# Choice and gather of layer 1's own experts in one stage, its choice in four parts, on 8 cores of Trainium2

## The chip, the cores and the metric

The kernel runs on the 8 cores of one Trainium2 chip. Cores 0 to 4 hold the 256 latent tokens, cores 5 to 7 the 128 context tokens. No core waits for another. The metric is device microseconds of the slowest core; before the change the median of three runs was 1988.25 us (1980.65 to 1992.01).

## What is computed

Two trunk layers and a final norm. Each layer: modulated norm, one wide projection, three mixers (differential attention, retention, neighbourhood attention with a relative bias), a gated merge, then a second norm and a retrieval of experts. The retrieval is what the change is about:

```python
def one(xt):
    q = (xt @ wq).reshape(t, PEER_HEADS, 2, PEER_DKEY // 2)      # 8 heads, two halves of 128
    s1 = einsum('thd,nd->thn', q[:, :, 0], subkeys[0]); s2 = einsum('thd,nd->thn', q[:, :, 1], subkeys[1])
    v1, i1 = top_k(s1, 16); v2, i2 = top_k(s2, 16)
    cand = (v1[..., :, None] + v2[..., None, :]).reshape(t, PEER_HEADS, 256)
    sc, pos = top_k(cand, 16)
    ids = take_along_axis(i1 * 128 + i2 (all pairs), pos)        # one of 16384 experts
    g = softmax(sc)
    a = gelu(einsum('thkd,td->thk', u_tab[ids], xt))
    return einsum('thk,thkd->td', g * a, v_tab[ids])
```

A token has 8 heads x 16 = 128 slots, each with a row of 1024 floats (4 KB) of both tables.

## The kernel before

The stages of `program` run one after another: a stage is a block with one list of instructions per engine (`block.sync` is SP, `block.scalar` ScalarE, `block.vector` VectorE, `block.tensor` TensorE, `block.gpsimd` GpSimd). The order on an engine is written by hand, engines meet by semaphores (`wait_ge`, `then_inc`), and the next stage begins when all engines are through. At its end SP clears the stage's semaphores one by one.

**Layer 0** computes all 256 tokens on every core. Its projection (`project`) takes 20 weight units of 1 MB: SP loads a unit, ScalarE writes its high part (`high_unit`, L244), VectorE the rest (`low_unit`, L254), TensorE does 24 matmuls. SP also loads modulation rows (`late_rows`, 512 KB) between the units, and VectorE adds them up. GpSimd first issues `expand_biases` (L358), 16 transfers from DRAM to DRAM of 64 KB in rows of 64 floats, and later turns the rotary columns. The biases are read when attention begins. Layer 0's experts are dense: `spread_gates` builds a table of gates in two halves of 128 tokens, SP stores the first in four quarters (L2221), waits for all four, then issues the first expert rows (20 `load_u`, L2390, 5 `load_v`, L2395) and 8 loads of gates (L2381) into the place from which the quarters were stored, then the first quarter of the second half. `experts` follows.

**Layer 1** computes only the core's own tokens, up to T_OWN = 52. The stage `own_key_scores` makes queries in four chunks of 2 heads (eight weight units of 1 MB), VectorE picks the best 16 keys per head and half (`best(c)`, L2093 to L2105), adds pairs and picks 16 of them (`choice.sums`, L1643 to L1655), and after four heads decides (`choice.decide` L1720 to L1745, `second_keys` L1693, `finish` L1701 to L1706, `number` L2111). There are two decisions; the splits of three units and the second keys of the first decision are GpSimd's. After the first decision TensorE turns the slots so that they lie along partitions, ScalarE copies them (`expert_ids`), and GpSimd issues six pairs of gathers (L1964 for u, L1968 for v). A gather fetches 128 rows for 2 tokens x 64 slots, 512 KB from each table; there are 2 x 26 = 52. The seventh waits for the next stage.

That is `gather_experts`. Per gather: TensorE spreads the tokens' rows over 128 partitions (four matmuls, L2660 and L2662), VectorE multiplies with the u rows and sums (L2640), ScalarE applies gelu (L2622), VectorE weighs (L2631), TensorE adds up the v rows (two matmuls in fp32, shown as four, L2675). A ring of six buffers holds u rows, another six v rows; GpSimd asks for u(q) when product q - 6 is done, for v(q) when sum q - 6 is done. `final` norms and stores.

## Time and profile before

| | us |
|---|---|
| median of 3 runs | 1988.25 (1980.65 to 1992.01) |
| the profiled execution, its own time | 1985.61 |
| span of its slowest core, core 5 | 1984.1 |
| spans of the other cores | 1953.7 to 1975.6 |
| key stage of layer 1 on core 5 (1718 to 1801) | 83 |
| gather stage on core 5 (1801 to 1975) | 174 |

The profile comes from one execution, on its slowest core; times are us from the span's start. Busy over the span: TensorE 1692.0 (85%), VectorE 1367.1 (69%), ScalarE 797.8 (40%), GpSimd 343.0 (17%). PE is TensorE, PEld its weight loads, DVE VectorE, ACT ScalarE, POOL GpSimd, SPq SP's DMA issues. In a timeline, a bracket at the end of a row gives the idle time before it and who ended it. The granted clock (PEclk) is a share of TensorE's 2.4 GHz; 0.50 is its 1.2 GHz level.

### The profile page before, as it was taken

How to read it: one execution, taken by the hardware profiler on the slowest of the kernel's cores; microseconds unless marked ns; L12 is line 12 of the kernel's file. 1: busy time of each engine (PE TensorE's matmuls, PEld its weight loads, DVE VectorE, ACT ScalarE, POOL GpSimd, SP SyncE). 2: the span in 40 equal slices, each digit the busy share in tenths (PEclk: the TensorE clock that was granted, in tenths of full speed). 3: DMA queues.
4: the chain of work that ended last, by engine and by line, in shares of the span. 5: the costliest groups of instructions: out<-in, count | busy, mean ns of one | idle time of the engine just before them, and what ended most of it. 6: DMA issues, size and time to landing. Idle time of an engine off the chain costs nothing. (4 is left out here: it accounts for less than half of the span.)

```text
span 1984.1 us, 24862 instructions; the slowest of 8 cores (1953.7 to 1984.1 us)
## 1 busy us (share of the span) xinstructions
PE 1692.0 (85%) x8893; PEld 1368.2 (69%) x8893; DVE 1367.1 (69%) x2319; ACT 797.8 (40%) x1203; POOL 343.0 (17%) x298
## 2 busy tenths in 40 slices
PE   2699868987888599999999999999979669646897
PEld 2577656777647589999999999999767556432332
DVE  5485765765989677777878787878455557694444
ACT  1222634324128455455454454454243456420001
POOL 0370020004238200000000000000032110144552
PEclk7888768998899799999999999999889869877999
DMA  9893355874342999999999999998175149517996
GB/s 267 198 266 110 93 182 157 266 210 94 103 150 62 254 244 259 242 237 235 239 236 213 232 219 231 227 226 200 42 226 180 49 154 306 191 40 247 313 305 212
DMA packets 264411, 392.74 MB, mean 198 GB/s; under 512 B 23937, under 2 KB 173729, under 8 KB 264161
## 3 DMA queue, kind: packets, MB, share of 16 engines
q1 hardware_dynamic: 215249, 319.27, 62.3%
q0 software_dynamic: 16400, 56.16, 9.0%
q10 hardware_dynamic: 32640, 15.74, 4.4%
q8 instruction: 71, 1.16, 0.3%
q14 instruction: 51, 0.42, 0.1%
HBM read 371.43 MB, written 21.71 MB: 198 GB/s over the span
## 5 line engine op out<-in xcount | busy, mean ns | idle before, releaser
L230 PE MATMUL ps_act<-h_hi,u_hi 128*128 128x256 f32 x1024 | 292.2, 285 | 21.3 <-DVE u_lo L2513 21.3
L231 PE MATMUL ps_act<-h_lo,u_hi 128*128 128x256 f32 x1024 | 292.2, 285 | 0.0
L232 PE MATMUL ps_act<-h_hi,u_lo 128*128 128x256 f32 x1024 | 292.1, 285 | 0.0
L244 ACT ACTIVATE w_high<-w_raw 128x2048 fp32r<-128x2048 f32 x93 | 178.6, 1922 | 253.3 <-PE proj_acc L232 112.0
L254 DVE TENSOR_TENSOR w_low<-w_raw,w_high 128x2048 fp32r<-128x2048 f32 x86 | 205.0, 2388 | 88.6 <-ACT w_high L244 55.8
L254 POOL TENSOR_TENSOR w_low<-w_raw,w_high 128x2048 fp32r<-128x2048 f32 x7 | 33.7, 4816 | 1145.1 <-ACT w_high L244 1145.0
L230 PEld LDWEIGHTS ps_act<-h_hi,u_hi 128*128 128x128 f32 x1024 | 198.8, 194 | 26.7 <-DVE u_lo L2513 21.9
L2532 DVE TENSOR_TENSOR v_lo<-gates_tile,v_hi 128x1024 fp32r<-128x1024 f32 x128 | 156.9, 1225 | 73.0 <-ACT v_hi L2493 72.5
L231 PEld LDWEIGHTS ps_act<-h_lo,u_hi 128*128 128x128 f32 x1024 | 198.8, 194 | 4.8
L230 PE MATMUL expert_acc<-v_hi,w_hi 128*128 128x512 f32 x512 | 200.9, 392 | 0.2 <-DVE v_lo L2532 0.2
L231 PE MATMUL expert_acc<-v_lo,w_hi 128*128 128x512 f32 x512 | 200.7, 392 | 0.0
L232 PE MATMUL expert_acc<-v_hi,w_lo 128*128 128x512 f32 x512 | 199.2, 389 | 0.0
L232 PEld LDWEIGHTS ps_act<-h_hi,u_lo 128*128 128x128 f32 x1024 | 198.7, 194 | 0.0
L2508 DVE STREAM_TRANSPOSE gates_tile<-gates_tile 128x1024 f32<-128x1024 f32 x128 | 158.3, 1238 | 14.8 <-PEq L2256 14.8
L2513 DVE TENSOR_TENSOR u_lo<-gates_tile,u_hi 128x1024 fp32r<-128x1024 f32 x128 | 156.4, 1223 | 1.3 <-ACT u_hi L2470 1.0
L230 PE MATMUL proj_acc<-w_high,h_hi 128*128 128x512 f32 x296 | 123.4, 417 | 36.0 <-PEq L430 20.6
L2470 ACT ACTIVATE u_hi<-gates_tile 128x1024 fp32r<-128x1024 f32 x128 | 134.9, 1054 | 12.8 <-DVE gates_tile L2508 12.7
L2493 ACT ACTIVATE v_hi<-gates_tile 128x1024 fp32r<-128x1024 f32 x128 | 135.7, 1060 | 2.6 <-issue 0.6
L2640 DVE CUSTOM_DVE_ANT_0 products<-w_raw,ps_token 128x1024 f32<-128x1024 f32 x52 | 63.5, 1222 | 100.6 <-PE ps_token L2662 64.2
L2485 ACT ACTIVATE w_hi<-gates_tile 128x256 fp32r<-128x256 f32 x128 | 53.6, 419 | 194.6 <-PE expert_acc L232 179.8
L232 PE MATMUL proj_acc<-w_high,h_lo 128*128 128x512 f32 x296 | 122.4, 414 | 0.0
L231 PE MATMUL proj_acc<-w_low,h_hi 128*128 128x512 f32 x296 | 122.0, 412 | 0.0
(384 smaller groups left out, 3401.3 us busy)
## 6 DMA issues: line engine op xcount, KB each, us to landing
w_raw<-w_in_in SPq DMA_DIRECT2D x64, 1024.0 KB, 9.7
gates_tile<-peer_u_in SPq DMA_DIRECT2D x512, 128.0 KB, 7.9
gates_tile<-peer_v_in SPq DMA_DIRECT2D x128, 512.0 KB, 9.9
w_raw<-w_mod_in SPq DMA_DIRECT2D x32, 512.0 KB, 5.4
gates_tile<-gate_scratch ACTq DMA_DIRECT2D x120, 128.0 KB, 9.1
w_raw<-w_branch_in SPq DMA_DIRECT2D x12, 1024.0 KB, 6.8
proj<-w_mod_in SPq DMA_DIRECT2D x16, 512.0 KB, 8.1
late_rows<-w_mod_in SPq DMA_DIRECT2D x16, 512.0 KB, 10.9
```

The costliest lines, as they stand in the source:

```text
L230: pe.matmul(out, ah, bh, start=first, stop=False, skip_group_check=True)
L231: pe.matmul(out, ah, bl, start=False, stop=False, skip_group_check=True)
L232: return pe.matmul(out, al, bh, start=False, stop=last, skip_group_check=True)
L244: act.activation(b.whi[:, n % b.spl, :], b.wraw[:, raw, :], ACT.Copy).then_inc(high, 1)
L254: dve.tensor_tensor(b.wlo[:, n % b.low_spl, :], b.wraw[:, (n + first) % RAW, :], b.whi[:, n % b.spl, :].bitcast(F32), ALU.subtract).then_i ...
L2470: act.activation(uhi[:, e % 2, :], u_t[:, e % 2, :], ACT.Copy).then_inc(u_high, 1)
L2485: act.activation(whi[:, e % 2, :], wt[:, e % 2, :], ACT.Copy).then_inc(w_high, 1)
L2493: act.activation(vhi[:, e % 2, :], v[:, e % ROW_RING, :], ACT.Copy).then_inc(v_high, 1)
L2508: dve.transpose(u_t[:, e % 2, :].rearrange("p (k m c) -> p m k c", m=4, c=32), u[:, e % ROW_RING, :].rearrange("p (m k c) -> p m k c", m=4 ...
L2513: dve.tensor_tensor(ulo[:, e % 2, :], u_t[:, e % 2, :], uhi[:, e % 2, :].bitcast(F32), ALU.subtract)\
L2532: dve.tensor_tensor(vlo[:, e % 2, :], v[:, e % ROW_RING, :], vhi[:, e % 2, :].bitcast(F32), ALU.subtract).then_inc(v_low, 1)
L2640: dve.tensor_tensor_reduce(prod[:, :], b.u_ring[slot], xb[:, q % 2].rearrange("p c n -> p (c n)"), 1.0, 0.0, ALU.mult, ALU.add, accum_out= ...
```

## The change

- **One stage, `own_key_experts`**, in place of `own_key_scores` and `gather_experts`. The choice is made in four decisions of two heads (DECISIONS), a gather is for 4 tokens x 32 slots (TOGETHER, PART), still 128 rows and still 52 gathers (4 x 13). The first decision comes right after the first chunk of queries, ahead of the splits of units 4 to 7 and of the other three `best`. All splits and second keys are VectorE's. GpSimd only issues gathers.
- **Rings of 12**: the buffers of before and 12 more over the place of the split weights. Gather 2 waits until all splits are done, gather 6 until all weight matmuls are. Weights are written into 4 windows instead of 6.
- VectorE's products (`meet`) and TensorE's sums (`add_up`) of gathers 0 to 20 stand between the pieces of decisions 1 to 3 by the table BESIDE; gathers 21 to 51 follow them.
- **Biases by ScalarE** in layer 0: one of the 16 transfers behind each of `high_unit` 1 to 16 of the projection, instead of all on GpSimd's queue at the stage's start.
- **First rows by quarter**: in `spread_gates` SP waits for the store of quarter q alone before it loads the rows that overwrite it. Quarter 0 frees u 0 to 3; quarter 1 u 4 and v 0 to 2; quarter 2 v 3, v 4 and the gates.

```diff
 FIRST_RING = 6
 
 
-def expand_biases(eng, b, a, l):
+BIASES = H * LAT // GRID_W
+
+
+def expand_biases(eng, b, a, l, wanted=range(BIASES)):
 
 
     for r in range(LAT // GRID_W):
         for h in range(H):
+            if r * H + h not in wanted:
+                continue
             table = a["na_pad"][l, h, 7 - r:11 - r, :]
...
-                if l == 0:
-                    expand_biases(pool, b, a, l)
                 done, place = 0, 0
...
                 for n in range(NORM_AHEAD, 2 * N):
                     high_unit(act, b, landed, multiplied, high, n)
+                    if l == 0 and n <= BIASES:
+                        expand_biases(act, b, a, l, [n - 1])
...
-PAIRS = T_OWN // 2
-HALVES = 2
-HALF = SLOTS // HALVES
-GATHERS = HALVES * PAIRS
-GATHER_RING = 6
+TOGETHER = 4
+GROUPS = T_OWN // TOGETHER
+DECISIONS = 4
+PART = SLOTS // DECISIONS
+GATHERS = DECISIONS * GROUPS
+GATHER_RING = 12
+WINDOWS = 4
 WINDOW = 64
+BESIDE = ((0, 0, 3), (3, 3, 3), (3, 3, 3))
 
 
 @contextmanager
 def gather_buffers(nc, b):
 
-    free = [b.wraw[:, i // 2, i % 2 * D:i % 2 * D + D] for i in range(2 * RAW)]
...
+def gather_rings(b):
+
+    free = [b.x[:, 0, :], b.x[:, 1, :], b.gate[0][:, 0, :], b.gate[0][:, 1, :]]
+    free += [b.wraw[:, i // 2, i % 2 * D:i % 2 * D + D] for i in range(2 * RAW)]
+    free += [b.over_split[:, i, :] for i in range(12)]
+    return free[0::2], free[1::2]
...
+                def keep_part(i):
+
+                    act.wait_ge(numbered, i + 1)
+                    for k, src in enumerate((choice.out[:, 0, 0, part(i)], choice.ids[:, part(i)])):
+                        last = act.activation(many[:, i % 2, k, :, :], src.unsqueeze(1).to_broadcast([P, TOGETHER, PART]),
+                                              ACT.Copy)
+                    last.then_inc(many_kept, 1)
+                    act.wait_ge(part_turned, i + 1)
+                    for k, (kept, done) in enumerate(((b.ids, ids_in), (b.part_gates, gates_in))):
+                        for r in range(TOGETHER):
+                            rows = slice(PART * r, PART * r + PART)
+                            first = (i % 2) * 256 + (1 - k) * P
+                            src = tp[rows, first:first + P].rearrange("p (t n) -> p t n", n=TOGETHER)[:, 0:GROUPS, r]
+                            last = act.activation(kept[rows, i, :], src, ACT.Copy)
+                        last.then_inc(done, 1)
+
+                def gelu(n):
+                    act.wait_ge(dotted, n + 1)
+                    act.activation(act_out[:, n:n + 1], dots[:, n:n + 1], ACT.Gelu_apprx_tanh).then_inc(gelu_done, 1)
+
+                for n in (1, 2, 3):
                     high_unit(act, b, landed, multiplied, high, n)
...
+                keep(0)
+                act.wait_ge(k_turned, 1)
+                act.activation(skt[:, :, :].rearrange("p s n -> p (s n)"), tp[:, 0:256], ACT.Copy).then_inc(k_copied, 1)
+                keep_turned(0)
+                high_unit(act, b, landed, multiplied, high, 4)
+                keep(1)
+                keep_turned(1)
+                high_unit(act, b, landed, multiplied, high, 5)
+                choice.exponentials(act, 0)
+                high_unit(act, b, landed, multiplied, high, 6)
+                keep_part(0)
+                high_unit(act, b, landed, multiplied, high, 7)
+                for c in (2, 3):
                     keep(c)
...
+                for i in range(1, DECISIONS):
+                    for n in gathers(i, 0):
+                        gelu(n)
+                    choice.exponentials(act, i)
+                    for n in gathers(i, 1):
+                        gelu(n)
+                    keep_part(i)
+                    for n in gathers(i, 2):
+                        gelu(n)
+                for n in LATER:
+                    gelu(n)
...
+                def weigh(n):
+
+                    dve.wait_ge(gelu_done, n + 1)
+                    dve.wait_ge(gates_in, n // GROUPS + 1)
+                    if n >= WINDOWS:
+                        dve.wait_ge(summed, n - WINDOWS + 1)
+                    dve.tensor_scalar(b.window[:, n % WINDOWS, W - 1:W - 1 + TOGETHER], b.member[:, :], act_out[:, n:n + 1],
+                                      gates[:, n:n + 1], ALU.mult, ALU.mult).then_inc(weighed, 1)
+
+                def meet(those):
+
+                    for n in those:
+                        dve.wait_ge(spread, n + 1)
+                        dve.wait_ge(u_in[n % GATHER_RING], 16 * (n // GATHER_RING + 1))
+                        if n:
+                            dve.wait_ge(dotted, n)
+                        dve.tensor_tensor_reduce(prod[:, :], u_ring[n % GATHER_RING],
+                                                 xb[n % 2][:, :, :].rearrange("p c n -> p (c n)"), 1.0, 0.0, ALU.mult,
+                                                 ALU.add, accum_out=dots[:, n:n + 1]).then_inc(dotted, 1)
+                        if n > those[0]:
+                            weigh(n - 1)
+                    if len(those):
+                        weigh(those[-1])
+
+                dve.memset(b.member[:, :], 0.0).then_inc(cleared, 1)
...
+                best(0)
+                choice.sums(dve, b, link, 0, PER // 2)
+                choice.decide(dve, b, link, 0)
+                choice.second_keys(dve, 0)
+                choice.finish(dve, link, 0)
+                number(0)
+                for n in (4, 5, 6, 7):
+                    low_unit(dve, b, high, multiplied, split, n, ahead=NORM_AHEAD)
...
+                for c in (1, 2, 3):
                     best(c)
-                    for n in range(2 * c + 4, min(2 * c + 6, 2 * N)):
-                        if n not in by_pool:
-                            low_unit(dve, b, high, multiplied, split, n, ahead=NORM_AHEAD)
-                    choice.sums(dve, b, link, PER // 2 * c, PER // 2)
-                    if c == per_decision - 1:
-                        choice.decide(dve, b, link, 0)
-                    if c == per_decision:
-                        choice.finish(dve, link, 0)
-                        number(0)
-                choice.decide(dve, b, link, 1)
-                choice.second_keys(dve, 1)
-                choice.finish(dve, link, 1)
-                number(1)
+                for i in range(1, DECISIONS):
+                    choice.sums(dve, b, link, PER // 2 * i, PER // 2)
+                    meet(gathers(i, 0))
+                    choice.decide(dve, b, link, i)
+                    choice.second_keys(dve, i)
+                    meet(gathers(i, 1))
+                    choice.finish(dve, link, i)
+                    number(i)
+                    meet(gathers(i, 2))
+                meet(LATER)
+                dve.wait_ge(summed, GATHERS)
+                dve.wait_ge(dotted, GATHERS)
...
+                def spread_group(n):
+
+                    if n >= 2:
+                        pe.wait_ge(dotted, n - 1)
+                    pick = b.pick[:, n % GROUPS, :, :].rearrange("p h n -> p (h n)")
+                    for c in range(2):
+                        cs = slice(c * 512, c * 512 + 512)
+                        pe.matmul(xb[n % 2][:, c, :], pick, b.rows_hi[:, cs], start=True, stop=False, skip_group_check=True)
+                        last = pe.matmul(xb[n % 2][:, c, :], pick, b.rows_lo[:, cs], start=False, stop=True,
+                                         skip_group_check=True)
+                    last.then_inc(spread, 1)
+
+                def add_up(those):
+
+                    for n in those:
+                        if n + 2 < GATHERS:
+                            spread_group(n + 2)
+                        slot, t = n % GATHER_RING, TOGETHER * (n % GROUPS)
+                        pe.wait_ge(weighed, n + 1)
+                        pe.wait_ge(v_in[slot], 16 * (n // GATHER_RING + 1))
+                        for c in range(2):
+                            last = pe.matmul(acc[0:W, c, :], b.window[:, n % WINDOWS, W - 1 - t:2 * W - 1 - t],
+                                             v_ring[slot][:, c * 512:c * 512 + 512], start=(n == 0),
+                                             stop=(n == GATHERS - 1), skip_group_check=True)
+                        last.then_inc(summed, 1)
...
+                pe.wait_ge(rows_kept, 2)
+                pe.wait_ge(qt_kept, N)
+                pe.wait_ge(prepared, 2 + TOGETHER)
+                spread_group(0)
+                pe.wait_ge(picked, N)
+                spread_group(1)
+                for i in range(1, DECISIONS):
+                    add_up(gathers(i, 0))
+                    add_up(gathers(i, 1))
+                    turn_part(i)
+                    add_up(gathers(i, 2))
+                add_up(LATER)
+
...
+            @block.gpsimd
+            def _(pool):
+                for n in range(GATHERS):
+                    slot = n % GATHER_RING
+                    index = bass.IndirectOffsetOnAxis(ap=b.ids[:, n // GROUPS, n % GROUPS:n % GROUPS + 1], axis=0)
+                    if n % GROUPS == 0:
+                        pool.wait_ge(ids_in, n // GROUPS + 1)
+                    if n == 2:
+                        pool.wait_ge(split, 2 * N - NORM_AHEAD)
+                    if n == 6:
+                        pool.wait_ge(multiplied, 2 * N)
+                    if n >= GATHER_RING:
+                        pool.wait_ge(dotted, n - GATHER_RING + 1)
+                    pool.indirect_dma_start(out=u_ring[slot], out_offset=None, in_=a["peer_u"].rearrange("l n d -> (l n) d"),
+                                            in_offset=index).then_inc(u_in[slot], 16)
+                    if n >= GATHER_RING:
+                        pool.wait_ge(summed, n - GATHER_RING + 1)
+                    pool.indirect_dma_start(out=v_ring[slot], out_offset=None, in_=a["peer_v"].rearrange("l n d -> (l n) d"),
+                                            in_offset=index).then_inc(v_in[slot], 16)
 
 
...
+def quarter_rows(i, q):
+
+    quarter = P * NK // 4
+    ends = [sum(FIRST_TILE_PARTS[:i]) + (e + 1) * D for e in range(ROW_RING)]
+    return [e for e, end in enumerate(ends) if (end - 1) // quarter == q]
...
                 for q in range(4):
                     sp.wait_ge(gates_out[q], 16)
-                first_loads(sp)
+                    first_loads(sp, q)
...
-                        for e in range(ROW_RING):
+                    def first_loads(sp, q):
+
+                        for e in quarter_rows(0, q):
                             load_u(b, a, l, sp, e, u_in)
+                        for e in quarter_rows(1, q):
                             load_v(b, a, l, sp, e, v_in)
-                        for e in range(GATE_RING):
-                            load_gates(b, sp, e, g_in, 1)
+                        if q == 2:
+                            for e in range(GATE_RING):
+                                load_gates(b, sp, e, g_in, 1)
 
```

## Rows read from the trace of the kernel before

**Rows 1.** Busy us of each engine by stretches, core 5; clock, DMA share, GB/s

```profile
1740.00:1776.00 36.00, 17.86 (x78) 13.98 (x79) 34.56 (x175) 6.90 (x13) 11.78 (x3) 0.76 0.00 1
...
1776.00:1800.00 24.00, 3.76 (x16) 2.56 (x14) 16.36 (x69) 3.35 (x9) 11.85 (x12) 0.50 0.80 262
...
1820.00:1900.00 80.00, 73.90 (x199) 28.10 (x198) 34.63 (x75) 5.11 (x25) 45.93 (x50) 1.00 1.00 314
```

**Rows 2.** Who waited for whom, 1800 to 1974: us in total, times, longest

```profile
DVE products L2640 <- PE ps_token L2662: 64.2, 37, 10.4
...
DVE products L2640 <- DMA w_raw<-peer_u_in,expert_ids: 36.4, 15, 4.2
```

**Rows 3.** Timeline of TensorE, gather stage: start us, us, instruction, count

```profile
1802.46 0.63 PE L2660 MATMUL ps_token<-h_rows_hi,row_picks 128*128 128x512 f32 x1
...
1806.77 1.93 PE L2675 MATMUL expert_acc<-w_raw,weight_window 128*64 128x512 f32 x4
...
1809.77 1.93 PE L2675 MATMUL expert_acc<-w_raw,weight_window 128*64 128x512 f32 x4
```

**Rows 4.** Timeline of VectorE, key stage of layer 1

```profile
1728.94 0.89 DVE L2093 MAX8 best_keys<-ps_s 128x8 f32<-128x128 f32 x4
...
1734.22 6.25 DVE L254 TENSOR_TENSOR w_low<-w_raw,w_high 128x2048 fp32r<-128x2048 f32 x1
...
1753.07 0.73 DVE L1643 TENSOR_TENSOR sums<-best_keys 128x32 f32<-128x32 f32 x8
...
1756.12 0.22 DVE L1720 TENSOR_TENSOR exps<-best_sums 128x64 f32<-128x64 f32 x1
...
1763.30 0.89 DVE L2093 MAX8 best_keys<-ps_s 128x8 f32<-128x128 f32 x4
...
1789.61 1.23 DVE L1693 TENSOR_TENSOR column_equal<-column_equal,key_index_f 128x1024 f32<-128x1024 f32 x1
...
1792.99 0.20 DVE L2113 TENSOR_SCALAR slot_ids<-best_column 128x64 f32<-128x64 f32 x1
```

**Rows 5.** Timeline of GpSimd's first gathers; DMA issues of all (us to landing last)

```profile
1776.83 1.05 POOL L1964 DMA_INDIRECT w_raw<-peer_u_in,expert_ids  x1 [11.25 <-ACT expert_ids L2060]
...
1790.55 1.09 POOL L1968 DMA_INDIRECT gates<-peer_v_in,expert_ids  x1 [0.27 <-issue]
...
w_raw<-peer_u_in,expert_ids POOLq DMA_INDIRECT x52, 10.0
```

**Rows 6.** Timeline of TensorE, and pieces of the chain that ended last

```profile
1968.53 3.60 PE L2675 MATMUL expert_acc<-x,weight_window 128*64 128x512 f32 x8
...
1974.89 0.03 SPq L203
...
1975.99 3.55 DMA final_gain<-norm_f_in
```

**Rows 7.** Timelines of SP, VectorE, TensorE; DMA queues of 50:100, then of 212:230

```profile
72.75 10.62 SPq L279 DMA_DIRECT2D late_rows<-w_mod_in  x1
...
92.41 1.28 DVE L296 SCALAR_TENSOR_TENSOR late_sums<-late_rows,condition,late_sums 128x1024 f32<-128x1024 f32 x1 [14.47 <-DMA late_rows<-w_mod_in]
...
95.95 0.80 PE L230 MATMUL proj_acc<-w_high,h_hi 128*128 128x512 f32 x1 [11.51 <-DVE w_low L254]
...
q0 software_dynamic: 1280, 1.10, 20.8%
...
q1 hardware_dynamic: 4144, 1.08, 27.3%
```

**Rows 8.** Timelines of SP and ScalarE, and busy time by stretches, 630 to 700

```profile
633.36 21.22 SPq L2221 DMA_DIRECT2D gate_scratch<-gates_tile  x4
...
683.22 0.76 SPq L2221 DMA_DIRECT2D gate_scratch<-gates_tile_first  x1
...
697.95 0.39 ACT L2476 ACTIVATE gates_tile<-ps_act 128x256 f32<-128x256 f32 x1 [3.06 <-DMA gate_scratch<-gates_tile_first]
...
660.00:670.00 10.00, 8.49 (x67) 7.72 (x67) 9.34 (x24) 5.33 (x11) 0.00 (x0) 1.00 0.65 192
```

More of the change, by code:

```diff
@@ L1991, in own_key_scores @@
         pss = ps("ps_s", [P, 2, 512])
[L1992 to L2003 removed]
+        choice = Choice(nc, ctx, b, l, PER // 2)
@@ new lines, in own_key_experts, with part, gathers @@
+        many = sb("slots_many", [P, 2, 2, TOGETHER, PART])
+        u_ring, v_ring = gather_rings(b)
+        gates = b.part_gates[:, :, :].rearrange("p h j -> p (h j)")
+        xb = (pt, pss)
+        with stage(nc, "keys_in", "k_turned", "k_copied", "high", "split", "multiplied", "q_kept", "q_turned", "qt_kept",
+                   "scored", "picked", "dve_done", "numbered", "many_kept", "part_turned", "ids_in", "gates_in",
+                   "rows_turned", "rows_kept", "cleared", "prepared", "spread", "dotted", "gelu_done", "weighed", "summed",
+                   "gated", "added", *Choice.SEMAPHORES, also=[*landed, *u_in, *v_in]) as (
+                keys_in, k_turned, k_copied, high, split, multiplied, q_kept, q_turned, qt_kept, scored, picked, dve_done,
+                numbered, many_kept, part_turned, ids_in, gates_in, rows_turned, rows_kept, cleared, prepared, spread,
+                dotted, gelu_done, weighed, summed, gated, added, *choice_sems), nc.Block() as block:
+            choice.semaphores(*choice_sems)
+            def part(i):
+                return slice(i * PART, i * PART + PART)
+            def gathers(i, place):
+                first = sum(map(sum, BESIDE[:i - 1])) + sum(BESIDE[i - 1][:place])
+                return range(first, first + BESIDE[i - 1][place])
+            LATER = range(sum(map(sum, BESIDE)), GATHERS)
```

204 lines of the change are left out of this document (36 added, 168 removed).

## The prediction

> **What bounds the kernel now.** I read the spans of the cores first: no core waits for another, so the time is that of the slowest, core 5 (1984.1 of 1985.61 us), and a stall counts if most cores have it. Then I looked in the busy time by stretches for places where TensorE and the DMA engines are idle together. The last stage of layer 1 has two. From 1740 to 1776 VectorE is busy 34.56 of 36 us with the choice of experts and the DMA engines move 1 GB/s; from 1776 to 1800 TensorE has 3.76 us of work in 24; only then does the long stretch with both full begin, 1820 to 1900, DMA share 1.00 at 314 GB/s [rows 1]. In the waits of 1800 to 1974, VectorE's row products wait 64.2 us for TensorE and 36.4 us for the rows [rows 2]: two limits, nearly equal. TensorE's is the step between two groups of row sums, 1809.77 - 1806.77 = 3.0 us at 2.4 GHz [rows 3]. The DMA's is 2 x 512 KB at 314 GB/s, 1.0486 MB / 314 = 3.34 us [rows 1]. The 52 gathers should take 52 x 3.0 = 156 us by TensorE; they end at 1968.53 + 3.60 = 1972.1 [rows 6], 165 us after the first sum at 1806.77 [rows 3], so ring stalls cost about 10 us. Two further holes lie in layer 0: TensorE waits 11.51 us at 95.95 [rows 7], and again before 700, where ScalarE gets its first gates at 697.95 [rows 8].
>
> **Part A, choice and gather in one stage.** TensorE's work per gather is the same four spread matmuls and two sums, so its floor stays 3.0 us. What moves is the start. On VectorE, best(0) takes 1728.94 to 1734.22 = 5.3 us, sums of two heads 1753.07 to 1756.12 = 3.05, a decision of four heads 1756.12 to 1763.30 = 7.2, and second keys, finish and number 1789.61 to 1793.2 = 3.6 [rows 4]. With two heads the four large operations of the decision and two of the last three halve: the row of second keys is 1.23 us for 1024 elements, so some 0.55 us less for each of six [rows 4], and the small ones 0.3 in all: about 7.2 us instead of 10.8 (estimates). Four decisions cost 28.8 instead of 21.6 us, and three splits that GpSimd made come to VectorE (2.3 us each): VectorE has some 14 us more work, but in another order.
> - First numbers: 1734.2 + 3.05 + 7.2 = 1744.4; with 3 us for ScalarE's copies the first gather is issued near 1747 instead of 1776.83 [rows 5]. The 3 us decide nothing, by the next point.
> - Gathers from the third on wait for the splits of units 4 to 7: 4 x 2.3 us and some 1.6 us in which TensorE must free a buffer, so 1755. Twelve can be out: 20 more issues at 1.25 us (twelve issues, eleven steps, from 1776.83 to 1790.55 [rows 5]) end at 1780, and the rows have landed by about 1788 at 314 GB/s.
> - VectorE goes on with three best (15.8 us) to 1771, sums and second decision (10.2) to 1781.6. Here the first product can start; before, its spread matmuls ran at 1802.46 [rows 3]. First sum of rows on TensorE ends about 1787, 2.5 us of it for a cold clock (0.63 us a spread matmul, as at 1802.46, which is the 1.2 GHz level [rows 3]).
> - From there VectorE alternates: per three products about 5.5 us, per decision 10 us in two or three pieces. Followed gather by gather, TensorE (3 x 3.0 us per group of three) is late more often than VectorE; sum 18 ends at 1843.5, 2.7 us later than 1787 + 18 x 3.0 would have it. The remaining 33 at 3.0, less the spreads that the last two lack (2.3), end at about 1940.
> - The ring: twelve gathers ahead are 36 us, less the 10.0 us of a landing [rows 5]. The DMA engines fall behind by 3.34 - 3.0 = 0.34 us a gather, 14 us over the 40 that are left, so the ring should hold; six ahead gave 18 - 10 = 8 us, used up after 8 / 0.34 = 24 gathers. I allow 2 us: the sums end at 1942 instead of 1972.1, a gain of 30.
> - Given back: the stage clears its semaphores before SP may load the last gain. The clears run from 1974.89 to the issue at 1975.99, 19 of them, 0.058 us each [rows 6]. The merged stage has 63, so 2.5 us more on the path (the gain's 3.55 us load ends last there).
> - Hidden: ScalarE's table loads between exp and gelu (it idles between gathers, and loads before it waits), the wait of a weight for a window (4 windows; the sum it asks for is already done when its spread was).
> Part A: -27.5 us; bounds -15 (below) and -31 (no bubble, no stall).
>
> **The DVE trap.** GpSimd now issues gathers while VectorE is busy throughout. The trace shows twelve issues between 1776.83 and 1790.55 beside a full decision on VectorE, 1.05 and 1.09 us for the first and last [rows 5]. The Trainium skill (SBUF — State Buffer, SBUF: two separate sides) says that descriptors can't be written while VectorE holds the shared port, and puts a 620 ns transfer at 3100 ns then; by it, issues here would be several times longer, and the trace disagrees for this mix of operations.
>
> **Part B, first rows by quarter.** SP issued the stores of the gates from 633.36 for 21.22 us (to 654.6), then waited for all four to land, issued 33 loads and then the next store at 683.22; the next stage begins only when SP is through, and ScalarE waits for the landing of that store until 697.95 [rows 8]. With the change the first loads go out at about 655 behind the stores. The loads took SP 18.9 us (20 + 5 + 8 issues, the last at 683.2), so it would be through at 654.6 + 18.9 = 673.5, up to 9.7 us earlier. But the DMA engines have no such room: their share is 0.65 in 660 to 670 [rows 8] and full on both sides, so bytes can move up by 3.5 us only. I take 3.5, the DMA's bound; ends 0 and 9.7.
>
> **Part C, biases.** Sixteen transfers of 64 KB, 1.1 MB in pieces of 256 B (64 numbers, by the code), take 20.8% of the 16 engines over 50 us on GpSimd's queue = 10.4 us, in the stretch where SP's issue of modulation rows takes 10.62 us, the rows land so late that VectorE waits 14.47 us at 92.41, and TensorE waits 11.51 us [rows 7]. Moved to ScalarE, one behind each unit, only about seven of sixteen fall in that stretch. On SP's queue the same transfers took 27.3% of 18 us for fourteen [rows 7], 0.35 us each. So 10.4 - 7 x 0.35 to 0.65 = 6 to 8 us of DMA time leave the stretch, and the rest goes where TensorE, not the DMA, is the limit. The issue on ScalarE (18 / 14 = 1.3 us on SP at most) follows the unit's high part and ends before the next buffer is free: TensorE needs some 5 us a unit (24 matmuls of 512 columns at 2.4 GHz), so it would cost only above some 3 us. Without the biases the loads (1.5 MB per unit, 300 GB/s) still sit at the limit of 314, so not all of 11.5 us goes. I take 6.5, ends 0 and 11.5. Against this part: all engines' DMAs share the same 16 DMA engines (DMA: Bandwidth & Descriptors, Issuing engines are not separate DMA queues, in the Trainium skill), so another queue by itself would win only issue time; by that reading C is 0.
>
> **Sum.** 1985.6 - 27.5 - 3.5 - 6.5 = 1948.1 for the profiled execution; the median of the three runs, 1988.25, lies 2.6 above it, so about 1951.
>
> **The rivals.**
> - The rows take TensorE's place (0.15). If the ring doesn't cover the DMA's pace, for example because eight cores start together, each gather costs 3.34 us from 1787: 1787 + 52 x 3.34 = 1960.7, A becomes -11.4 + 2.5 = -9, the total -19: 1969. For it: 36.4 us of such waits [rows 2]; against it: the doubled ring.
> - C and B bring nothing (0.10): the DMA engines are as full as before at both places, and what was moved is only renamed. 1985.6 - 27.5, at the median 1961. For it speaks that the DMA engines are full after 670 as well; against it SP's 10.62 us.
> - Better than taken (0.08): the whole 11.5 of C, 9.7 of B, A at its floor -28.5: 1988.25 - 50 = 1938.
> - Issues starve (0.04). The mechanism: descriptor writing stands behind VectorE's operations. At three times the 1.05 us of an issue, 2 x 3.15 = 6.3 us a gather as long as VectorE is full: 2 + (1840 - 1755) / 6.3 = 15 gathers by 1840, then 37 at 3.34 to 1964 and some 8 to land and sum, so that the sums end where they did. A is then +2.5, the total -7.5: about 1981. The rule of the skill above is what would bring it.
> - Slower (0.03): TensorE stays at 1.2 GHz through the interleaved part, since its work comes in groups of three between decisions. It was at 0.50 with 3.76 us of work in 24 [rows 1]. A gather then takes 5.5 us (all matmuls near doubled) instead of 3.0. Twenty-one gathers so: +52, A +25, with B and C +15: 2003. It decides above 15 cold gathers (37.5 / 2.5). Against it: at 5.5 us per gather TensorE would be busy nearly all the time, and the stretch 1820 to 1900, so filled (73.90 of 80), ran at 1.00 [rows 1].
>
> **How the numbers follow.** The forecast has 0.60 and, alone, 1944 to 1959. 0.5% is 10 us, about what a measurement of this kernel can tell from no change. For 8 in 10 the range takes in the better case nearly (1938) and the rows-bound case (1969): 1935 to 1971. Faster holds all but half of the starved case and the slower one: 0.93; same 0.04; slower 0.03.
>
> **What would show it.** Right: gather 1 issued near 1747 less what B and C saved, no gap with both TensorE and DMA idle after it, TensorE full from first product to end with steps of 3.0 us, waits for the rows under 5 us in total, TensorE's stall before 100 down to some 5 us, the first gates some 3 us earlier. Wrong: waits of VectorE for gathered rows of 15 us or more (rows-bound), issues of 2 us or more, the clock at 0.50 between groups, VectorE's decisions longer than 7.2 us, an issue on ScalarE of over 3 us before the next unit, or a new hole at a stage's start.

## The result, and the profile after

The median of the changed kernel is 1973.1 us, of the kernel before beside it 1988.6 us; the ratio is 0.9919 (95% interval 0.9898 to 0.9939), so some 16 us gained where 37 were forecast. The time lies 22 us above the forecast and 2 above the range. In some executions one die runs at a lower clock and is some per cent longer; the ratios and the medians of cores leave these out. The profiled execution took 1968.8 us. First the spans of its cores, by core (us from the first to the last instruction, mean granted TensorE clock):

```profile
core 1: 1967.2 us, clock 0.931
core 2: 1948.7 us, clock 0.925
...
core 5: 1950.7 us, clock 0.926
...
core 7: 1966.8 us, clock 0.912
```

Core 5, on which the forecast was worked out, fell from 1984.1 to 1950.7 us. The sum had 1948.1 us, less 1.5 outside the span, so it was 4 us short there. But core 1 went from 1962.8 to 1967.2 us and is now the slowest. Core 7, on the other die, is only 0.4 us shorter here, with its clock at 0.81 and 0.87 in the gathers (below). Over sixteen runs of the changed kernel the dies do part: the medians of cores 0 to 3 have a mean of 1956.8 us, those of cores 4 to 7 1946.5, and the slowest core is one of the first four in 14 of them. The question is thus why. Here are the timelines of the cores, cut at six places; each number is the mean of four cores of the profiled execution. The cuts are the starts of the first and the last matmul of line L230 into expert_acc in the experts stage, of the first gather, of the first and the last product of VectorE, of the gating, and the end:

```
us                        experts  ..1st   ..1st    ..last   ..gating  ..end
                          stage    gather  product  product
before        cores 0-3   717.2    348.4   23.1     155.9    5.3       12.1
              cores 4-7   717.0    352.5   26.0     160.9    5.3       11.9
after         cores 0-3   717.2    321.8   49.3     159.2    5.3       14.3
              cores 4-7   718.0    321.0   36.9     163.2    5.3       14.5
```

Counted from the end of the experts stage, the first gather comes 27 us sooner on cores 0 to 3 and 32 on cores 4 to 7. The next column is the one that matters: cores 4 to 7 reach their first product 36.9 us behind the first gather, near the forecast's 34.6, and cores 0 to 3 only after 49.3. The 163.2 holds two cores with a low clock, 169.8 us on core 6 and 165.5 on core 7 against 159.1 and 158.3 on cores 4 and 5. The clock of core 6, then of core 7:

```profile
1770.00:1840.00 70.00, 67.88 (x159) 25.16 (x157) 43.83 (x131) 13.20 (x46) 37.17 (x39) 0.81 0.89 287
```

```profile
1800.00:1830.00 30.00, 28.94 (x68) 10.62 (x66) 20.98 (x73) 6.27 (x22) 15.71 (x16) 0.81 0.86 280
1830.00:1870.00 40.00, 38.94 (x97) 14.88 (x97) 23.10 (x57) 6.80 (x24) 22.55 (x24) 0.87 0.91 295
```

The stretch in question on core 5, then on core 1: timeline of ScalarE, with the idle time ahead of an instruction and its releaser in brackets.

```profile
1735.30 0.74 ACT L2056 ACTIVATE expert_ids<-ps_sk 32x13 uint32<-32x13 f32 x4 [0.78 <-PE ps_sk L2226]
...
1753.74 0.60 ACT L2034 ACTIVATE queries<-ps_q 128x512 f32<-128x512 f32 x1 [6.86 <-PE ps_q L232]
...
1760.01 1.02 ACT L2082 ACTIVATE h_rows_lo<-ps_q 128x1024 fp32r<-128x1024 f32 x1 [1.18 <-PE ps_q L2273]
```

```profile
1736.80 0.73 ACT L2056 ACTIVATE expert_ids<-ps_sk 32x13 uint32<-32x13 f32 x4 [0.78 <-PE ps_sk L2226]
...
1759.69 0.60 ACT L2034 ACTIVATE queries<-ps_q 128x512 f32<-128x512 f32 x1 [11.41 <-DMA cst<-const_in]
...
1776.83 1.02 ACT L2082 ACTIVATE h_rows_lo<-ps_q 128x1024 fp32r<-128x1024 f32 x1 [9.84 <-DMA w_raw<-w_mod_in]
```

The two cores get their first numbers 1.5 us apart and their last copy 16.8 us apart. The releasers named on core 1 are transfers that landed long before, which means that the profile found none (why, below). What the copies wait for had been done. TensorE, core 1, and then VectorE, core 1:

```profile
1754.70 0.40 PE L232 MATMUL ps_q<-w_high,h_lo 128*128 128x512 f32 x1
```

```profile
1759.62 0.87 DVE L2113 MAX8 best_keys<-scores_rest 128x8 f32<-128x128 f32 x4 [3.33 <-remote]
...
1771.12 0.28 DVE L2116 FIND_INDEX8 key_index<-best_keys,scores_rest 128x8 uint32<-128x128 f32 x1
...
1777.55 0.73 DVE L1648 TENSOR_TENSOR sums<-best_keys 128x32 f32<-128x32 f32 x8 [6.15 <-remote]
...
1787.70 1.22 DVE L2143 CUSTOM_DVE_ANT_0 products<-x,ps_qt 128x1024 f32<-128x1024 f32 x1
```

The query product ends at 1755.1 and its copy starts at 1759.69; the sums need only VectorE's own search, over at 1771.4, and start at 1777.55. Work is done, and the instruction that waits for it by a semaphore starts 3 to 6 us late. It ends for three engines at the same moment: VectorE, ScalarE and GpSimd all go on between 1759.6 and 1760. From 1750 to 1790 these three engines start 162 instructions on core 1. Of the 45 that wait for a semaphore, 11 have an idle time of 1.5 us or more before them; of the 117 that wait for none, no one has more than 0.3. So I read it as a semaphore's update that comes late. It speaks against the late loading of code, which would hold up the others too. On core 5 the same sums start with no idle time at 1762.27, and its first product at 1772.41. It is not the clock either: the late die's mean is 0.926, the other's 0.921. What else goes on in this stretch is GpSimd's gathers. Core 1:

```profile
1737.80 2.99 POOL L2302 DMA_INDIRECT x<-peer_u_in,expert_ids  x1 [31.19 <-ACT expert_ids L2056]
1741.06 1.85 POOL L2306 DMA_INDIRECT x<-peer_v_in,expert_ids  x1 [0.27 <-issue]
...
1747.88 0.94 POOL L2302 DMA_INDIRECT w_raw<-peer_u_in,expert_ids  x1 [2.56 <-DVE w_low L254]
1749.09 0.94 POOL L2306 DMA_INDIRECT w_raw<-peer_v_in,expert_ids  x1 [0.27 <-issue]
...
1759.93 0.93 POOL L2302 DMA_INDIRECT over_split<-peer_u_in,expert_ids  x1 [2.67 <-DMA cst<-const_in]
...
1773.20 0.94 POOL L2306 DMA_INDIRECT over_split<-peer_v_in,expert_ids  x1 [0.27 <-issue]
```

From 1747.88 on twenty DMAs leave, one every 1.21 us: eight, a pause that a late update makes, then twelve. The first late update falls on the seventh. The kernel before has a row of twelve as well, on the same core of the same die:

```profile
1768.34 1.05 POOL L1964 DMA_INDIRECT w_raw<-peer_u_in,expert_ids  x1 [11.23 <-ACT expert_ids L2060]
...
1782.06 1.09 POOL L1968 DMA_INDIRECT gates<-peer_v_in,expert_ids  x1 [0.27 <-issue]
```

and it delays nothing: the first product follows the first gather by 23.1 us on cores 0 to 3 and by 26.0 on cores 4 to 7. An unbroken row is thus not enough by itself.

Two of the issues are slow, 2.99 and 1.85 us, on core 5 as well (2.98 and 1.85). They are the two that stand beside VectorE's splits of weights. VectorE, core 1:

```profile
1735.39 6.69 DVE L254 TENSOR_TENSOR w_low<-w_raw,w_high 128x2048 fp32r<-128x2048 f32 x3
```

The profile itself treats the dies differently. Its line on one group of issues from 1737 to 1790, on core 1, where the median time to the landing is missing, and on core 5:

```profile
over_split<-peer_u_in,expert_ids POOLq DMA_INDIRECT x6
```

```profile
over_split<-peer_u_in,expert_ids POOLq DMA_INDIRECT x6, 12.9
```

In all fourteen traces of this case one die has fewer landings on record than the other, in the kernel before 941 of 1192 on each of cores 0 to 3 and 1051 on cores 4 to 7. In every trace with a late die, it is that die. So the late die can be told from the kernel before, and it is open whether the chip or the recording of it makes the difference, since no run here is known to have been taken without recording.

The rest of the stage is as forecast on core 5. The stretches that answer to [rows 1]:

```profile
1736.00:1772.00 36.00, 21.90 (x96) 16.77 (x96) 31.26 (x146) 7.33 (x13) 25.97 (x24) 0.83 0.81 259
1790.00:1830.00 40.00, 36.26 (x99) 13.75 (x98) 32.01 (x100) 8.91 (x28) 23.40 (x25) 1.00 0.97 320
1830.00:1900.00 70.00, 68.81 (x187) 26.22 (x186) 33.44 (x71) 6.48 (x33) 42.92 (x47) 1.00 0.98 321
```

and what VectorE's products waited for there, 1772 to 1932, all of it, against [rows 2]:

```profile
DVE products L2143 <- PE ps_qt L2237: 28.4, 18, 1.8
DVE products L2143 <- PE ps_s L2237: 28.3, 19, 1.7
DVE products L2143 <- DVE dots L2143: 0.5, 3, 0.2
```

The stretch in which the DMA engines moved 1 GB/s now moves 259, and no product waits for its rows on core 5.

### The profile page after: what moved, and what is told of

It reads as the page before. It is cut to its first block and busy times, and to the rows that moved or that the text cites. A ratio compares the mean times of both kernels' runs of the same rounds, so it can differ in the third digit from the quotient of the medians.

```text
span 1967.2 us, 24970 instructions; the slowest of 8 cores (1943.2 to 1967.2 us)
## 1 busy us (share of the span) xinstructions
PE 1682.5 (86%) x8897; PEld 1357.3 (69%) x8897; DVE 1368.2 (70%) x2371; ACT 805.9 (41%) x1237; POOL 305.1 (16%) x278
## 5 line engine op out<-in xcount | busy, mean ns | idle before, releaser
L230 PE MATMUL ps_act<-h_hi,u_hi 128*128 128x256 f32 x1024 | 292.4, 286 | 18.2 <-DVE u_lo L2622 18.2
L230 PEld LDWEIGHTS ps_act<-h_hi,u_hi 128*128 128x128 f32 x1024 | 199.0, 194 | 23.8 <-DVE u_lo L2622 19.0
L230 PE MATMUL expert_acc<-v_hi,w_hi 128*128 128x512 f32 x512 | 201.1, 393 | 0.1
L254 POOL TENSOR_TENSOR w_low<-w_raw,w_high 128x2048 fp32r<-128x2048 f32 x4 | 18.1, 4528 | 1120.1 <-ACT w_high L244 1120.1
L2617 DVE STREAM_TRANSPOSE gates_tile<-gates_tile 128x1024 f32<-128x1024 f32 x128 | 158.3, 1238 | 11.7 <-PEq L2365 11.7
L230 PE MATMUL proj_acc<-w_high,h_hi 128*128 128x512 f32 x296 | 120.7, 408 | 40.8 <-DVE w_low L254 20.7
L2585 ACT ACTIVATE gates_tile<-ps_act 128x256 f32<-128x256 f32 x128 | 49.0, 383 | 167.9 <-PE ps_act L232 166.2
```

The source lines that it names most:

```text
L230: pe.matmul(out, ah, bh, start=first, stop=False, skip_group_check=True)
L254: dve.tensor_tensor(b.wlo[:, n % b.low_spl, :], b.wraw[:, (n + first) % RAW, :], b.whi[:, n % b.spl, :].bitcast(F32), ALU.subtract).then_i ...
L2585: act.activation(act_out[:, e % 2, :], pa[:, e % 2, 0:TOK], ACT.Gelu_apprx_tanh)\
L2617: dve.transpose(u_t[:, e % 2, :].rearrange("p (k m c) -> p m k c", m=4, c=32), u[:, e % ROW_RING, :].rearrange("p (m k c) -> p m k c", m=4 ...
```

## The experiments

Theory 1: while GpSimd issues gathers, semaphore updates come late on the four cores of one die, and this takes A's gain on those four. Against it stood: B and C lose what A gains; the stall belongs to a place in the program; it is the bytes, or the number of gathers under way. The three parts come first, singly, then the gathers held back.

**A alone** (the biases back on GpSimd's queue, the first rows back behind all four quarters):

```diff
-                    if l == 0 and n <= BIASES:
-                        expand_biases(act, b, a, l, [n - 1])
...
-                    first_loads(sp, q)
+                first_loads(sp)
```

> Part A alone (the merged stage), biases and first rows as before. Theory 1: with gathers in flight, semaphore updates of the engines come late on cores 0 to 3 (one of VectorE 6.1 us late at 1777.5 on core 1), so that these cores lose there the 12 us by which their first product follows the first gather later (49 us, against 37 on cores 4 to 7). Then A alone takes cores 4 to 7 about 25 us down and cores 0 to 3 about 0, and the slowest core decides: 1988 - 8 = 1980 (1974 to 1986). Rival: A gives its 27 us on all cores and it is B and C that lose: 1961.

Ratio 0.9982 (0.9944 to 1.002). **B alone**, that edit the other way on the kernel before:

> Part B alone (first rows sent for by quarter). In the traces of before and after the first matmul of the experts stage comes 7 to 14 us earlier with B and C together. Theory 1: B alone gives about 3.5 of it at the end: 1985 (1980 to 1988). Rival: what starts earlier is given back in the experts stage: 1988.

Ratio 0.9987 (0.9953 to 1.002). **C alone**:

> Part C alone (biases issued by ScalarE). TensorE's stalls of 8 to 11 us around 95 us have shrunk to 2 to 4 us on six of eight cores with the change. Theory 1: about 6.5 us at the end: 1982 (1977 to 1986). Rival: the issues on ScalarE and the core-to-core spread take it back: 1988.

Ratio 0.9979 (0.9938 to 1.002). None can be told from no change by its slowest core. The spans of all eight cores say more: for each core its median over the runs, then the mean of cores 0 to 3 and of cores 4 to 7.

```
us (chip of the single parts)  cores 0-3   cores 4-7   all
before                         1969.8      1973.8      1971.8
A alone                        1961.5      1974.8      1968.2
B alone                        1964.1      1968.0      1966.1
C alone                        1967.1      1965.7      1966.4
```

A gives 8.3 us on one die and costs 1.0 on the other. In A's profiled execution the first product follows the first gather by 35.6 us on cores 0 to 3 and by 50.6 on cores 4 to 7: as theory 1 has it, but with the dies exchanged. It is one die, and not always the same. B gives 5.7 and C 5.4 us in the mean. Drawn again at random from the same runs, such a mean moves by some 5 us either way (an estimate), so C alone does not stand clear of nothing.

**The gathers held back** until the key work is done:

```diff
                     if n == 2:
                         pool.wait_ge(split, 2 * N - NORM_AHEAD)
+                        pool.wait_ge(rows_kept, 2)
```

> The changed kernel, with GpSimd waiting ahead of gather 2 until the rows of h are kept, so that gathers 2 to 11 do not run beside the key work. Theory 1 (gathers in flight make semaphore updates late on cores 0 to 3): the 11 us wait of ScalarE ahead of the fourth query copy is gone on cores 0 to 3, their first product follows the first gather by 37 us instead of 49, cores 4 to 7 stay within 3 us, and the time falls from 1972 to about 1962. Rival (the stall is tied to a place in the program, such as the loading of code, and not to the gathers): the wait stays 11 us and the time stays or rises by up to 8 us, since 50 gathers at 3.34 us now start 14 us later.

Ratio 0.9891 (0.9821 to 0.9961). The first product now comes 35.9 us behind the first gather on both dies; ScalarE's copy on core 7 waits for TensorE, 6.85 us. So the stall is not tied to that place in the code. But cores 4 to 7 then take 172.4 us from the first to the last product, cores 0 to 3 160.5. Timeline of VectorE, core 7 of this kernel:

```profile
1764.10 1.21 DVE L2143 CUSTOM_DVE_ANT_0 products<-w_raw,ps_qt 128x1024 f32<-128x1024 f32 x1
...
1773.57 0.33 DVE L1657 MAX8 best_sums<-sums 128x8 f32<-128x50 f32 x2 [6.98 <-issue]
...
1777.02 0.09 DVE L1660 MATCH_VALUE_LOAD best_pos<-best_sums,sums 128x8 f32 x1 [3.12 <-issue]
...
1782.24 0.09 DVE L1664 MATCH_VALUE_LOAD sums<-best_sums,sums 128x8 f32 x1 [4.76 <-remote]
```

GpSimd's unbroken run of issues, now from 1748.69 to 1776 on this core, has taken its stall along, into the second decision. The time to the first product was won and some 12 us lost behind it.

What is it in the gathers: the bytes, the number under way, or the pace of the issues? **At most three under way:**

```diff
+                    if n >= 3:
+                        pool.wait_ge(v_in[(n - 3) % GATHER_RING], 16 * ((n - 3) // GATHER_RING + 1))
```

> The changed kernel, with GpSimd waiting ahead of gather n until the rows of gather n-3 are in, so that at most 6 gather transfers (3 MB) are under way. Theory 1 (many gathers under way at once make the engines' semaphore updates late on one die): no update over 1 us late on any core, all cores 36 us from first gather to first product and 159 us from there to the last product; the slowest core 8 to 12 us earlier than in the changed kernel. Rival (it is the gathers' traffic as such, whatever their number): updates stay late by 5 to 17 us. A cost either way: the POOL queue waits for landings, so that a gather takes 10 us / 3 = 3.3 us, hardly more than TensorE's 3.0.

Ratio 0.9932 (0.9902 to 0.9962): 36.1 us on one die, 48.9 on the other, as without a cap. Issues still left in unbroken rows, of six to ten. **At most two** (the same with 2):

> As with three, but at most two gathers (4 transfers) under way. Theory 1: no late update either, but the rows come every 10 / 2 = 5 us, or 4 if a landing gets quicker with fewer beside it: 52 gathers take 208 to 260 us instead of 199, the end 10 to 50 us later than in the changed kernel. Rival: late updates as before.

Ratio 0.9903 (0.9873 to 0.9933): 36.1 and 35.8 us, and 161.1 and 160.9 us from the first to the last product. Theory 1 asked the same of three and of two, and held only for two; the rows did not get late either, as the expectation feared. A gather takes 3.5 us there, for a landing is quicker with fewer beside it. GpSimd, core 5 of this kernel:

```profile
1732.55 0.94 POOL L2304 DMA_INDIRECT w_raw<-peer_u_in,expert_ids  x1 [1.89 <-DMA gates<-peer_v_in,expert_ids]
1733.75 0.93 POOL L2308 DMA_INDIRECT w_raw<-peer_v_in,expert_ids  x1 [0.27 <-issue]
1735.81 0.94 POOL L2304 DMA_INDIRECT w_raw<-peer_u_in,expert_ids  x1 [1.13 <-DMA w_raw<-peer_v_in,expert_ids]
```

**A quarter of the bytes** (the kernel leaves out 3 KB of each row, and which rows it takes changes too; products and sums read the 1 KB four times over):

```diff
-out=u_ring[slot], out_offset=None, in_=a["peer_u"].rearrange("l n d -> (l n) d")
+out=u_ring[slot][:, 0:256], out_offset=None, in_=a["peer_u"].rearrange("l n (q e) -> (l n q) e", e=256)
```

> The changed kernel, gathering only 1 KB of each row instead of 4 KB (which rows and what is multiplied is then wrong; products and sums read the same kilobyte four times, so that their sizes stay): as many gathers, descriptors and issues, a quarter of the bytes. If late updates come from the bytes under way, they are gone and every core has its first product 35 to 37 us after its first gather. If they come from the issues and descriptors of GpSimd's queue, they stay, with 49 us on one die.

Ratio 0.9930 (0.9907 to 0.9952): 35.4 us on one die, 51.6 on the other. On core 0 transfers land 2.8 us after their issue and take 24.4% of the DMA engines, and still the other die is late. Neither bytes nor full DMA engines do it. Nor does the number under way: with one issue per 1.22 us and 2.8 us to the landing it is two or three transfers, fewer than the four that the cap of two gathers allows. DMA queue and issues of core 0, 1720 to 1800, then ScalarE on core 5:

```profile
q0 software_dynamic: 2064, 5.64, 24.4%
...
over_split<-peer_u_in,expert_ids POOLq DMA_INDIRECT x10, 2.8
```

```profile
1759.04 0.60 ACT L2034 ACTIVATE queries<-ps_q 128x512 f32<-128x512 f32 x1 [11.22 <-DMA cst<-const_in]
```

The changed kernel itself ran beside these three and once more beside the next three:

> The changed kernel itself, beside the variants of this call. On the first chip the late die was cores 0 to 3, on the second cores 4 to 7 (first gather to first product 49 us instead of 36). Expected: 0.992 of the kernel before, one die late again by 10 to 14 us at the first product or soon after.

> The changed kernel again, beside these three on the same chip: 0.992 to 0.9935 of the kernel before; one die with 49 us from first gather to first product, the other with 36.

Ratios 0.9936 (0.9914 to 0.9958) and 0.9914 (0.9871 to 0.9956); 36.1 and 50.7 us, and with the dies exchanged 49.7 and 35.4.

That leaves the pace. **Pauses between the issues** of gathers 2 to 13, and no cap:

```diff
+                    if 2 <= n < 14:
+                        for m in range(3):
+                            pool.tensor_scalar(pause[:, 6 * n - 12 + m:6 * n - 11 + m], b.ident[:, 0:1], 1.0, None, ALU.mult)
```

> The changed kernel, with three small operations of GpSimd (about 0.25 us each by rows of 128x8) behind each DMA issue of gathers 2 to 13, so that a gather takes GpSimd about 3.8 us instead of 2.4; nothing limits how many are under way. Theory rate (GpSimd's back-to-back issues make the semaphore updates late): the first product follows the first gather by 36 us on all cores, as with the cap of two. Theory depth (how many gathers are under way): it stays 49 us on one die. With 1 KB rows, where each landed within 3 us, it stayed, which speaks for rate.

Ratio 0.9874 (0.9810 to 0.9939). Issues come every 1.76 us instead of 1.21, and the first product 36.2 and 36.3 us behind the first gather: no late die there, with up to twelve gathers allowed under way (on cores 4 to 7 three to five transfers were). GpSimd, core 0 of this kernel:

```profile
1731.72 1.00 POOL L2303 DMA_INDIRECT w_raw<-peer_u_in,expert_ids  x1 [0.16 <-issue]
1732.74 0.56 POOL L2307 TENSOR_SCALAR pause<-cst 128x1 f32<-128x1 f32 x3
1733.47 1.00 POOL L2310 DMA_INDIRECT w_raw<-peer_v_in,expert_ids  x1 [0.16 <-issue]
```

Where the pauses end, the stall is back on two cores of the die with fewer landings on record: cores 0 and 1 need 165.8 and 164.7 us from the first to the last product, the other six 159.1 to 161.1. GpSimd and then VectorE, core 0, behind a row of seven:

```profile
1785.28 0.94 POOL L2303 DMA_INDIRECT over_split<-peer_u_in,expert_ids  x1 [0.30 <-issue]
```

```profile
1791.25 1.22 DVE L2144 CUSTOM_DVE_ANT_0 products<-over_split,ps_qt 128x1024 f32<-128x1024 f32 x1 [7.13 <-DMA proj<-w_mod_in]
```

**The cap of two on the first 24 gathers alone:**

> The cap of two gathers under way, for the first 24 gathers alone. Theory: no late die, 36 us to the first product and 159 us (with the cap on all gathers 161) to the last product on all cores; about 1.5 us better than the cap on all, 0.989 of the kernel before and 10 us under the changed kernel.

Ratio 0.9896 (0.9843 to 0.9949); 35.8 and 36.1 us. But cores 0 to 3 then need 169.0 us to the last product, cores 4 to 7 159.9: the expectation of 159 on both failed. GpSimd and then VectorE, core 1 of this kernel:

```profile
1839.21 0.94 POOL L2304 DMA_INDIRECT x<-peer_u_in,expert_ids  x1 [0.27 <-issue]
...
1851.33 0.94 POOL L2304 DMA_INDIRECT w_raw<-peer_u_in,expert_ids  x1 [0.27 <-issue]
1857.17 0.94 POOL L2308 DMA_INDIRECT w_raw<-peer_v_in,expert_ids  x1 [4.91 <-DMA w_raw<-peer_wq_in]
```

```profile
1856.88 1.22 DVE L2143 CUSTOM_DVE_ANT_0 products<-over_split,ps_s 128x1024 f32<-128x1024 f32 x1 [11.96 <-DMA proj<-w_mod_in]
```

Once the cap is off, GpSimd sends again without a pause, since its ring is free, and at the end of that row VectorE stands for 11.96 us. So the stall stands beside an unbroken row of seven or more issues at four places: in the key work, in the second decision, behind the pauses, and here.

**B and C together**, without A:

> Parts B and C together without A. B alone moved the mean over the eight cores by -5.7 us, C alone by -5.4, both with an interval for the slowest core that takes in 0. Theory (they add up, and nothing downstream takes them back): -11 in the mean over the cores, 0.9945 of the time before. Rival (they are two names for the same wait): -6, 0.997.

Ratio 0.9928 (0.9881 to 0.9975); in the mean over the cores 1957.7 us against 1968.1, so -10.4. That agrees with adding up (-11.1). On this chip all three can be set side by side:

```
us (the last chip)             cores 0-3   cores 4-7   all       slowest
before                         1968.3      1967.9      1968.1    1987.5
B and C                        1956.6      1958.7      1957.7    1973.7
A, B and C                     1955.4      1940.9      1948.1    1969.6
A, B, C, pauses                1943.2      1948.6      1945.9    1957.8
```

A takes 17.8 us off cores 4 to 7 and 1.2 off cores 0 to 3; the slowest core gets 4 of it. (The last row rests on four runs and its slowest core is uncertain by as much as its interval shows.) The four kernels that move or stretch the issues have the lowest ratios, 0.9874 (pauses), 0.9891 (held back), 0.9896 (cap on 24) and 0.9903 (cap of two), against 0.9914 to 0.9936 of the changed kernel, but the intervals overlap. That they beat it is shown in the stage, by 13 us of one die's way to the first product, and likely in the time; only the cap of two has no stall left anywhere in the stage.

## Why the prediction was wrong

- **That one core stands for all** failed: the step "a stall counts if most cores have it", which was named and then not applied to A. Part A was costed at -27.5 from core 5 alone. In the runs it gives 17.8 us on the undisturbed die of the last chip, 8.3 on that of the chip of the single parts, each uncertain by some 5 us, and about nothing on the other die.
- **Terms mis-sized by their base.** Mean of all cores before against the undisturbed dies after (A alone, cores 0 to 3: 35.6 us to the first product, 159.1 to the last): first gather -29 us (forecast -30); from it to the first product 24.6 before and 36 after, +11 (forecast 26.8 and 34.6, +8); from there to the gating 163.7 and 164.4, +1 (forecast 168.5 and 160.4, -8); clears +2.4 (+2.5). That is -14 or -15 instead of -27.5. The largest gap is the third, 9 us. Some 5 of them lie in the base, for core 5 took 163.3 us from the first to the last product and the mean core 158.4. Waits for rows [rows 2] do not make that difference, for the products waited 36.4 us for them on core 5, but 38.7, 43.8 and 51.0 on cores 4, 6 and 7. What core 5 had beside them is a clock of 0.83 from 1900 to 1920, with TensorE idle for 4 of the 20 us; the forecast counted all of it as a stall that the ring would remove:

```profile
1900.00:1920.00 20.00, 15.92 (x35) 5.75 (x36) 7.15 (x15) 0.82 (x4) 8.47 (x10) 0.83 0.88 290
```

  The other 4 lie in the changed stage. Its first sum ended 8.0 us after the first product on core 5, where 1787 - 1781.6 = 5.4 was forecast (clock 0.60 from 1772 to 1782); from gather 21 on the step was 2.99 us, as forecast.
- **A mechanism that the prediction did not have** is the other 12 to 15 us: late updates on one die, under GpSimd's unbroken issues. The text counted "20 more issues at 1.25 us" as free, since in [rows 5] twelve such issues stood beside full VectorE work at 1.05 to 1.09 us each. Most issues are indeed quick, 0.94 us now; a sign named for being wrong, an issue of 2 us or more, was seen once per core (2.99 us) and cost little. It is the other engines that wait. The one rival that looked at this place, that issues starve, had the direction turned round.
- On core 5 A's own steps held, once C and B had moved all by 8 us (the experts stage ends there 7.8 us sooner): first gather 1736.3 (forecast 1747 - 8 = 1739), second decision done and first product at 1772.4 (1781.6 - 8 = 1774), gating at 1936.0 (1942 - 8 = 1934). A decision took 7.1 us (7.2). Steps of 3.0 us, no wait for rows (2 us allowed), clock 1.00 from 1780 on: rows-bound and cold clock are out there. The cold clock did come, in part, on cores 6 and 7 (0.81 and 0.87), at 7 to 11 us.
- **B and C**: -10 forecast, -10.4 in the mean over the cores. How it splits is not settled: B gave 5.7 (forecast 3.5) and C 5.4 (6.5), each uncertain by some 5. On core 5 TensorE's stall fell from 11.51 to 3.52 us, VectorE's wait for the modulation rows from 14.47 to at most 3.65, and ScalarE has its first gates at 689.08 instead of 697.95 [rows 7, 8]. After, in the order TensorE, VectorE, ScalarE:

```profile
105.39 0.76 PE L230 MATMUL proj_acc<-w_high,h_hi 128*128 128x512 f32 x1 [3.52 <-DVE w_low L254]
```

```profile
108.89 1.28 DVE L296 SCALAR_TENSOR_TENSOR late_sums<-late_rows,condition,late_sums 128x1024 f32<-128x1024 f32 x1 [3.65 <-DMA late_rows<-w_mod_in]
```

```profile
689.08 0.39 ACT L2585 ACTIVATE gates_tile<-ps_act 128x256 f32<-128x256 f32 x1 [2.12 <-DMA gate_scratch<-gates_tile_first]
```

The Trainium skill's rule that issuing engines are not separate DMA queues (DMA: Bandwidth & Descriptors) would have given C nothing; the mean of -5.4 us speaks weakly against that, and whether the gain would come from spreading the transfers in time was not tried by itself. The Trainium skill's other rule, by which descriptors can't be written while VectorE holds the shared port (SBUF — State Buffer, SBUF: two separate sides), fits two issues only, the 2.99 and 1.85 us beside the splits; beside the search and the decisions most issues took 0.94 us, with VectorE busy 31.26 of 36 us. Whether the splits are the cause was not tried.

What stays open: why the updates come late on one die alone, what way they share with GpSimd's issues, and what part the recording has in it. The die was the same in all traces of a chip. That the pace does it rests on the pauses and the cap of two, which both stretched it, and on the stall's return where the pauses and the cap on 24 end; where between 1.76 and 1.21 us an issue the point lies, and how many in a row it takes, was not tried, and the harmless row of twelve in the kernel before says that something else belongs to it. Nor was the pace kept up through all gathers without a cap.

## What to carry to other kernels

Cost a change on each core before you add it up, and take the base of every term from the cores that will be slowest afterwards: a stall or a slow clock that one core has is worth nothing to the maximum once that core is cured. Ask of a stream of issues laid beside other work not only how long each takes but what the others do meanwhile. The sign is a wait that goes on after the work waited for has ended; a releaser that was done long before is none by itself, as such names also stand on core 1 of the kernel before (11.3 us of the products' waits), which has the shortest way of all from the first to the last product, 153.9 us. Then try it at a slower pace: a cap of two under way gave the rows in time all the same.

## What the runs showed of the hardware

- Beside indirect DMAs issued by GpSimd in an unbroken row of seven or more, one per 1.21 us, instructions of VectorE, ScalarE and GpSimd that wait for a semaphore started 3 to 8 us after the work waited for had ended, on the four cores of one die only: cores 0 to 3 in two executions of the changed kernel, cores 4 to 7 in a third and in A alone. It was so with 4 KB and with 1 KB rows and with three gathers under way; not with issues 1.76 us apart, nor with two gathers under way, nor beside the row of twelve in the kernel before.
- An issue beside VectorE's splits (128 x 2048 from SBUF) took 2.99 and 1.85 us, others 0.94.
- A transfer of 512 KB of gathered rows landed 10.0 us after its issue with many beside it [rows 5]; with two gathers under way the next pair could go 3.5 us after the one before.
- Clearing 44 semaphores more at a stage's end lengthened the way from the gating to the end by 2.4 us, 0.055 us each.
